# Parameter loads by rows, a weight block in eleven pieces, and norms between the down projections, in a one-layer encoder step on eight cores

### What is the reference?

```python
h = x + 0.5 * swiglu(rmsnorm(x, g_ffn1), w_ffn1_gu, w_ffn1_d)      # FFN 1, d_ff = 2816
z = rmsnorm(h, g_mix) @ w_in                                       # columns [u | q | k | v], 512 each
y_ssm = GLU(S5(u))            # 32 groups x 16, 64 complex states each; a_re, a_im, log_dt, b, c, d_skip, w_glu, b_glu
y_att = DiffAttn(q, k, v)     # 4 heads, ALiBi, block-causal; (softmax1 - lam * softmax2) v; running streams: 4096 cached keys
h = h + concat(y_ssm, y_att) @ w_out
h = h + CrossAttn(rmsnorm(h, g_cross), rmsnorm(mem))               # 256 memory tokens
x = h + 0.5 * swiglu(rmsnorm(h, g_ffn2), w_ffn2_gu, w_ffn2_d)      # FFN 2
y = rmsnorm(x, g_final)
lam = exp(sum(lambda_q[0]*lambda_k[0])) - exp(sum(lambda_q[1]*lambda_k[1])) + lam_init
```

### What does the change do?

1. Parameters: log_dt is loaded as 128 copies of its row of 32 (`dtraw`), ssm_d as 32 rows of 8 repeats of 16, b_glu as 4 rows of 128, lambda_q and lambda_k as a row each, the last four into `prm`, and PE's transposes turn them (70 rows). `sp_attn` is gone. The lambda matmul and its exps move to pairs 38 and 41.
2. wd[0] comes in 11 DMAs of two hidden chunks each, one after each pair of weight blocks from hp = 2 on, three after hp = 10, in both FFNs.
3. In both FFNs the norms of blocks 2, 3, 4 lie between the downs of si = 0: PE's part after downs 2, 6, 10, DVE's after 4, 8, 12. In FFN 1 the mixer's norms of blocks 0 and 1 lie between the downs of si = 1 (PE after 2, 6; DVE after 4, 8).
4. The mixer's other three norms have buffers of their own for squares (16 + 8) and the middle one a rate of its own. u goes by blocks: four chunks of blocks 0 and 1, then block 2, 3, 4, with four PSUM banks, and PE's norms after its tiles 2, 5, 7. DVE puts the first eight tiles, then both engines in turn. w_in's u block has a buffer of its own and is loaded when the last up is done; xnm is split in two.
5. The rotations start after u's first tile, with temporaries elsewhere; ScalarE waits for them in q's third chunk, as the temporaries lie in qT. Out's table reads the powers where they are (32 copies gone), T0 is cleared by a DMA from zeros in HBM on SP's queue.
6. `pool_attn` issues a key chunk ahead of the wait and the memset of ones; gate products come every sixth slot.

```diff
     def act_norm_rate(self, e, key, w):
         G = self.G
         G["n_mm"].wait_ge(e, (key, 7))
-        if self.act_norm_before is not None:
-            G["n_xn"].wait_ge(e, self.act_norm_before)
+        rs = self.norm_rs(key)
+        before = ("m", 1024) if key == ("m", 2048) else self.act_norm_before
+        if before is not None and rs is self.rs:
+            G["n_xn"].wait_ge(e, before)
...
-                if hp == (5 if f == 1 else 1) and si == 0:
+                if hp >= 2 and si == 0:
...
-                    e.dma_start(out=self.wd[0][:, :].rearrange("p (h n) -> p h n", n=512),
-                                in_=wdv[:, :, 0:512]).then_inc(G["d_wdA"].sem, G["d_wdA"].up(f))
+                    g = G["d_wdA"]
+                    for c in (hp - 2,) if hp < 10 else (8, 9, 10):
+                        e.dma_start(out=self.wd[0][:, c * 1024:(c + 1) * 1024].rearrange("p (h n) -> p h n", n=512),
+                                    in_=wdv[:, 2 * c:2 * c + 2, 0:512]).then_inc(g.sem, g.up((f, c)))
...
-            if si == 0:
-                for (b, c0, c1) in self.ffn_blocks(1):
-                    self.pe_norm(e, ("f", f, b), c1 - c0)
...
+                if si == 0 and n in (2, 6, 10):
+                    nb, n0, n1 = self.ffn_blocks(1)[n // 4]
+                    self.pe_norm(e, ("f", f, nb), n1 - n0)
+                if f == 1 and si == 1 and n in (2, 6):
+                    self.pe_norm(e, ("m", 512 * (n // 4)), 512)
...
     def pool_mix(self, e):
         G = self.G
+        G["f_up"].wait_ge(e, (1, 1, NHC - 1, 4))
+        self.pool_win(e, 0, 0)
         G["f_down"].wait_ge(e, (1, 1, 1, 4, 7))
-        self.pool_win(e, 0, 0)
         self.pool_win(e, 1, 1)
+        G["m_mm"].wait_ge(e, ("u", 0, 0))
+        self.pool_win(e, 0, 2)
         self.pool_s5_rotations(e)
-        G["m_mm"].wait_ge(e, ("u", 3, 2048))
-        self.pool_win(e, 0, 2)
...
     def act_mix(self, e):
         G = self.G
         G["f_res"].wait_ge(e, (1, 1, 4, 7))
-        for (c0, c1) in TB:
-            self.act_norm(e, ("m", c0), lambda kc: self.h(kc, c0, c1), c1 - c0)
+        h = lambda c0, c1: lambda kc: self.h(kc, c0, c1)
+        self.act_norm_squares(e, ("m", 1024), h(1024, 1536), 512)
+        self.act_norm_squares(e, ("m", 1536), h(1536, 2048), 512)
+        self.act_norm_rate(e, ("m", 1024), 512)
+        self.act_norm_squares(e, ("m", 2048), h(2048, T), 128)
+        self.act_norm_rate(e, ("m", 1536), 512)
+        self.act_norm_rate(e, ("m", 2048), 128)
...
     def dve_mix(self, e):
         G = self.G
         self.dve_lam(e)
-        G["f_down"].wait_ge(e, (1, 1, 1, 4, 7))
-        for (c0, c1) in TB:
-            self.dve_norm(e, ("m", c0), "g_mix", lambda kc: self.h(kc, c0, c1),
-                          lambda kc: self.fm(self.xnm, kc, c0, c1), c1 - c0)
+        self.dve_mix_u(e, 0, 4)
+        self.dve_mix_norm(e, 1024, 1536)
+        self.dve_mix_u(e, 4, 8)
+        self.dve_mix_norm(e, 1536, 2048)
+        self.dve_mix_u(e, 8, 12)
+        self.dve_mix_norm(e, 2048, T)
+        self.dve_mix_u(e, 12, 20)
         self.dve_s5_c(e)
-        self.dve_mix_pass(e, "u")
...
-        for gs in range(2):
-            src = bass.AP(tensor=W["ssm_log_dt"].tensor, offset=gs, ap=[[0, 64], [2, 16]])
-            e.dma_start(out=self.S("dt")[64 * gs:64 * gs + 64, :], in_=src, allow_slow_non_contiguous=True
-                        ).then_inc(g.sem, g.up(4 + gs))
-        g = G["d_dcol"]
-        for t in range(8):
-            e.dma_start(out=self.dcolB[16 * t:16 * t + 16, :],
-                        in_=W["ssm_d"].rearrange("(g h) -> h g", h=16), allow_slow_non_contiguous=True).then_inc(g.sem, g.up(t))
...
+        src = bass.AP(tensor=W["ssm_log_dt"].tensor, offset=0, ap=[[0, 128], [1, 32]])
+        e.dma_start(out=self.dtraw[:, :], in_=src).then_inc(g.sem, g.up(4))
+        src = bass.AP(tensor=W["ssm_d"].tensor, offset=0, ap=[[16, 32], [0, 8], [1, 16]])
+        e.dma_start(out=self.prm[32:64, 0:128].rearrange("p (t c) -> p t c", c=16), in_=src).then_inc(g.sem, g.up(5))
...
     def act_mix_pass(self, e, what, both):
...
+                if what == "q" and oc == 2 and c0 == 0:
+                    G["s_e"].wait_ge(e, "all")
...
     def sp_s5_u(self, e):
...
+        zero = bass.AP(tensor=self.alz.tensor, offset=0, ap=[[0, 128], [0, 2], [1, 2048]])
+        e.dma_start(out=self.T0[:, :].rearrange("p (a c) -> p a c", c=2048), in_=zero).then_inc(G["d_t0"].sem, G["d_t0"].up("zero"))
...
     def dve_s5_tables(self, e):
...
-        for k in range(1, 17):
-            for part in range(2):
-                x = e.tensor_copy(out=self.up[:, part * 256 + (k - 1) * 16:part * 256 + k * 16], in_=self.RP(part, k))
-        after(done(x))
...
-        e.memset(self.T0[:, :], 0.0).then_inc(G["s_tzero"].sem, G["s_tzero"].up("t0"))
...
-            if n > glu and gate < 32 and n % 3 == 0:
+            if n > glu and gate < 32 and n % 6 == 0:
                 self.dve_s5_glu(e, gate)
```

More of the change, by code:

```diff
@@ L219, in place @@
         self.U = at("s5U", 12992, 4 * T, BF16)
-        self.et = [at("s5et%d" % i, 8896 + 1024 * i, 1024) for i in range(2)]
+        self.et = [at("s5et%d" % i, 37184 + 1024 * i, 1024) for i in range(2)]
         self.E = at("s5E", 46016, 4096)
@@ L522, in dve_norm_x, with norm_rs @@
                       lambda kc: self.fm(self.xn, kc, c0, c1, SBS[0][1]), c1 - c0)
+    OWN = {("f", 1, 0), ("f", 1, 1), ("m", 1024), ("m", 1536), ("m", 2048)}
     def norm_sq(self, key, kc):
-        return self.sq8[key[2]][kc] if key in (("f", 1, 0), ("f", 1, 1)) else self.sq[kc % 2]
+        if key[0] == "f" and key in self.OWN:
+            return self.sq8[key[2]][kc]
+        if key in self.OWN:
+            return self.sqm[kc + 8 * (key[1] == 1536)] if key[1] < 2048 else self.sql[:, 128 * kc:128 * kc + 128]
+        return self.sq[kc % 2]
+    def norm_rs(self, key):
+        return self.rsm if key == ("m", 1536) else self.rs
     def act_norm(self, e, key, src, w):
@@ L535, in act_norm_squares @@
         G = self.G
-        own = key in (("f", 1, 0), ("f", 1, 1))
+        own = key in self.OWN
         for kc in range(KC):
@@ L575, in dve_norm @@
         for kc in range(KC):
-            e.scalar_tensor_tensor(out=dst(kc), in0=src(kc), scalar=self.gain(norm, kc), in1=self.rs[:, 0:w],
+            e.scalar_tensor_tensor(out=dst(kc), in0=src(kc), scalar=self.gain(norm, kc), in1=self.norm_rs(key)[:, 0:w],
                                    op0=ALU.mult, op1=ALU.mult).then_inc(G["n_xn"].sem, G["n_xn"].up((key, kc)))
@@ L791, in dve_ffn, with mix_tiles @@
                                        ).then_inc(G["f_res"].sem, G["f_res"].up((f, si, b, oc)))
+                if si == 0:
+                    self.dve_ffn_norm(e, f, n)
+                if f == 1 and si == 1 and n in (4, 8):
+                    self.dve_mix_norm(e, *TB[n // 4 - 1])
                 for i in self.y_after(f, si, n):
                     self.dve_y(e, i)
-    def mix_tiles(self):
+    def mix_tiles(self, what):
+        if what == "u":
+            return [(oc, c0, c1) for oc in range(4) for (c0, c1) in TB[:2]] + [(oc, c0, c1) for (c0, c1) in TB[2:] for oc in range(4)]
         return [(oc, c0, c1) for oc in range(4) for (c0, c1) in TB]
@@ L821, in pe_mix_pass @@
         G["d_wi%d" % slot].wait_ge(e, colblk)
-        tiles = self.mix_tiles()
-        wv = self.wi[slot][:, :].rearrange("p (k n) -> p k n", n=512)
+        tiles = self.mix_tiles(what)
+        wv = self.mix_w(colblk)[:, :].rearrange("p (k n) -> p k n", n=512)
+        ring = 4 if what == "u" else 2
         for n, (oc, c0, c1) in enumerate(tiles):
@@ L841, in mix_bank, with u_on_act @@
     def mix_bank(self, what, n):
-        return self.ps[(2 if what == "q" else 0) + n % 2]
+        return self.ps[n % 4 if what == "u" else (2 if what == "q" else 0) + n % 2]
+    def u_on_act(self, n):
+        return n >= 8 and n % 2 == 1
     def mix_src(self, what, n, w):
@@ L847, in mix_src, with dve_mix_u @@
         return self.mix_bank(what, n)[:, 0:w]
-    def dve_mix_pass(self, e, what):
+    def dve_mix_u(self, e, n0, n1):
         G = self.G
-        for n, (oc, c0, c1) in enumerate(self.mix_tiles()):
-            if n % 2 == 0:
+        what = "u"
+        for n, (oc, c0, c1) in enumerate(self.mix_tiles(what)):
+            if n0 <= n < n1 and not self.u_on_act(n):
                 G["m_mm"].wait_ge(e, (what, oc, c0))
@@ L1124, in act_s5_small @@
         if n == 35:
+            G["d_prm"].wait_ge(e, 8)
+            for gs in range(2):
+                x = e.activation(out=self.S("dt")[64 * gs:64 * gs + 64, :], in_=self.raw(self.dtraw, 64 * gs, 64, gs, [[2, 16]]), func=AF.Exp)
+            x.then_inc(G["s_a"].sem, G["s_a"].up("dt"))
+        if n == 41:
             self.act_lambda(e)
-            G["d_prm"].wait_ge(e, 5)
-            e.activation(out=self.S("dt"), in_=self.S("dt"), func=AF.Exp).then_inc(G["s_a"].sem, G["s_a"].up("dt"))
         if n == 62:
@@ L1738, in act_s5_glu @@
         G = self.G
```

(2 more changed lines are left out.)

146 lines of the change are left out of this document (80 added, 66 removed).

### What did one profiled run look like?

How to read it: one execution, slowest core, us unless ns; L and a number is a source line. 1 busy time by engine, 2 the same in 40 slices (tenths; PEclk the granted TensorE clock), 3 DMA queues, 4 the chain that set the end, 5 groups by cost and what they waited for, 6 DMA issues and landing times.

```text
span 2075.0 us, 33083 instructions; the slowest of 8 cores (2050.4 to 2075.0 us)
## 1 busy us (share of the span) xinstructions
PE 1806.1 (87%) x11902; PEld 963.6 (46%) x11902; DVE 784.8 (38%) x1853; ACT 626.0 (30%) x1266; POOL 195.1 (9%) x275
## 2 busy tenths in 40 slices
PE   7965989999987959988889886598899989999998
PEld 3432434555443434565677643143344434455555
DVE  4210231243125887743875431513342222122233
ACT  4110310211023222567678401516211130111122
POOL 3110100110003401110111000000001110011000
PEclk9987989999987979999899998599899989999999
DMA  7648812553033703794475407411327680144322
GB/s 158 112 53 96 111 27 81 67 77 42 1 42 127 106 3 121 163 187 71 62 104 73 174 20 132 72 21 21 41 33 105 78 121 1 21 62 64 49 82 92
DMA packets 196978, 159.40 MB, mean 77 GB/s; under 512 B 22624, under 2 KB 180480, under 8 KB 196292
## 3 DMA queue, kind: packets, MB, share of 16 engines
q0 software_dynamic: 152928, 92.01, 33.5%
q1 hardware_dynamic: 43892, 65.27, 11.1%
HBM read 210.64 MB, written 33.59 MB: 118 GB/s over the span
## 4 chain that ended last, share of the span: by engine, by line
PE 73%; DVE 10%; ACT 6%; issue 4%; DMA 4%; another core or an unknown queue 1%; DVEq 0%; SPq 0%; ACTq 0%; POOL 0%; POOLq 0%
PE pp L707 16%; PE pp L676 15%; PE pp L669 15%; PE pp L1817 6%; PE pp L935 3%; PE pp L2641 3%; PE pp L2230 2%; DVE s5xt L1331 2%; PE pp L2191 2%; PE pp L568 2%; ACT sq L542 2%; DMA wu<-w_ffn_gu 2%; PE pp L830 1%; DMA ktok<-ck 1%
## 5 line engine op out<-in xcount | busy, mean ns | idle before, releaser
L669 PE MATMUL pp<-xn,wg 128*128 128x512 bf16 (+1 forms) x1760 | 365.4, 349 | 37.8 <-DMA wg<-w_ffn_gu 33.4
L676 PE MATMUL pp<-xn,wu 128*128 128x512 bf16 (+1 forms) x1760 | 364.3, 350 | 12.3 <-DMA wu<-w_ffn_gu 12.3
L769 DVE TENSOR_TENSOR h<-pp,sg 128x512 bf16<-128x512 f32 (+1 forms) x220 | 134.6, 612 | 533.0 <-PE pp L676 507.1
L707 PE MATMUL pp<-h,wd 128*128 128x512 bf16 (+1 forms) x1760 | 330.5, 350 | 3.8 <-DVE hT L789 2.0
L727 ACT ACTIVATE sg<-pp 128x512 bf16<-128x512 f32 (+1 forms) x220 | 117.4, 533 | 541.8 <-PE pp L669 534.2
L669 PEld LDWEIGHTS pp<-xn,wg 128*128 128x128 bf16 x1760 | 159.7, 98 | 207.6 <-issue 47.6
L676 PEld LDWEIGHTS pp<-xn,wu 128*128 128x128 bf16 x1760 | 160.2, 98 | 182.2 <-issue 19.6
L707 PEld LDWEIGHTS pp<-h,wd 128*128 128x128 bf16 x1760 | 158.3, 98 | 170.8 <-issue 9.9
L2290 ACT ACTIVATE P<-pp 128x512 bf16<-128x512 f32 (+1 forms) x352 | 183.0, 586 | 68.0 <-PE pp L2191 34.7
L789 DVE SCALAR_TENSOR_TENSOR hT<-pp,hT 128x512 f32<-128x512 f32 (+1 forms) x80 | 48.5, 610 | 230.6 <-PE pp L707 230.6
L542 ACT ACTIVATE sq<-hT 128x512 bf16<-128x512 f32 (+1 forms) x160 | 81.2, 557 | 137.9 <-DVE hT L789 87.2
(11 more groups left out here) (312 smaller groups left out, 1867.1 us busy)
## 6 DMA issues: line engine op xcount, KB each, us to landing
wg<-w_ffn_gu POOLq DMA_DIRECT2D x44, 512.0 KB, 6.1
wu<-w_ffn_gu POOLq DMA_DIRECT2D x44, 512.0 KB, 8.0
wd<-w_ffn_d POOLq DMA_DIRECT2D x4, 2816.0 KB, 25.9
hT<-hsc SPq DMA_DIRECT2D x4, 2176.0 KB, 19.6
xstg<-xp SPq DMA_DIRECT2D x16, 512.0 KB, 5.6
ktok<-ck POOLq DMA_DIRECT2D x16, 512.0 KB, 9.1
vtc<-cv POOLq DMA_DIRECT2D x16, 512.0 KB, 6.5
yp<-yst SPq DMA_DIRECT2D x16, 512.0 KB, 2.6
```

Of the source, the lines that this page charges most:

```text
L669: m = e.matmul(pg[:, 0:w], lhsT=gv[:, kc, j * 128:(j + 1) * 128], rhs=self.fm(self.xn, kc, c0 - s0, c1 - s0, nc_), start=kc == 0, stop=kc ...
L676: m = e.matmul(pu[:, 0:w], lhsT=uv[:, kc, j * 128:(j + 1) * 128], rhs=self.fm(self.xn, kc, c0 - s0, c1 - s0, nc_), start=kc == 0, stop=kc ...
L707: m = e.matmul(pt[:, 0:w], lhsT=wv[:, hc, o * 128:(o + 1) * 128], rhs=self.fm(self.h1, hc, c0 - s0, c1 - s0, nc_), start=hc == 0, stop=hc ...
L769: e.tensor_tensor(out=self.fm(self.h1, hc, c0 - s0, c1 - s0, s1 - s0), in0=self.ps[2 * r + 1][:, 0:w], in1=self.sg[r][:, 0:w], op=ALU.mult ...
```

### How fast was the old version?

| | us |
|---|---|
| median of 3 runs | 2081.32 (2079.31 to 2084.42) |
| profiled execution | 2076.61 |
| its span on the slowest core (core 5), first to last instruction | 2075.0 |
| spans of the eight cores | 2050.4 to 2075.0 |
| PE busy | 1806.1 (87%) |
| DVE / ScalarE / POOL busy | 784.8 / 626.0 / 195.1 |

### What did the forecast say?

PE, busy 87% of the span, was taken as the bound, so only its standstills and half-clock time can be won. Gains 34 + 12 + 21 + 7 = 74 us gave 2002.6, plus 1.4 for the median: 2004 us, range 1984 to 2028.

### Faster or slower?

Change in run time: -4.1%.

The changed kernel takes **1995.45 us** (median, 1994.98 to 1997.24); the kernel before, beside it, 2080.32. The ratio is 0.9594, 95% interval 0.9573 to 0.9616. The predicted 2004 lies 9 us above, inside its range; the rival (c), 1995, names the time. The profiled execution took 1.6 us more than its span.

The account below looks back on a forecast made before the run.

Parts of the forecast that it names:

- rival (c): Mixer: norm instructions are not delayed by POOL's rotations; 9 us less than 2004, so 1995; chance 0.12.
- Part 1: FFN 1's early gate and up passes: row-wise parameters and w_down in pieces end PE's weight stall; 34 us, bounds 15 and 46.
- Which of the two causes hardly matters: Early weight stall: column-wise parameter loads or w_down's large block may cause it; both go, so the gain stands.
- 10.1 us of 13.8 are used and nothing is late: FFN 1 weight queue: gate block, up block and w_down piece fit within PE's work per pair of blocks.
- Part 2: Both FFNs: three norms moved between the downs cost 14.3 us, not 20.3; gain 6.0 per FFN, 12 us, bounds 4 and 18.
- Part 3: Mixer: S5's tables 32 us earlier, less 11 for two norms moved into FFN 1's downs; net 21 us, bounds 8 and 32.
- I take + 9.5: tables at D + 50.5: Mixer: POOL's rotations delay DVE's norms, so S5's tables start 50.5 us after the downs' end (D), not 41.
- Part 4: Attention: sparser gate products give 4 us, issuing the second key block earlier 3; gain 7 us.
- Downs beginning near 225 to 230: FFN 1: sign of a right forecast, the downs' start time in us, with three norms inside them.
- Rival (a): Early weight stall mostly stays, coming from eight cores reading weights at once; + 20 us, 2024; chance 0.12.
- (b): Mixer gives little: POOL excludes norms more, q is held up, tables start only at D + 65; 2022; chance 0.13.
- (d): FFN downs: PE's clock stays at half after a norm until the next; + 190 us, 2190; chance 0.02.

Follow-up runs that it names:

- part 1 alone: The kernel before with only the parameter loads by rows and w_down's first half in eleven pieces: ratio 0.9813, median 2042.4 us.
- the whole block alone: The changed kernel with w_down's first half in one transfer at its old place again: 2001.4 us, one execution, against 1995.3.

### Why was the prediction right or wrong, step by step?

**Part 1: right within what can be told.** 34 us predicted, 39 (30 to 48) measured for the part alone. On core 5 the stall and what hung on it were summed to 45.9 us; the downs start 44.9 us earlier there in part 1 alone and 45.5 in the changed kernel without the norms. "Core 6 sets the time at 2041" came out as 2042.6 on core 6, but by luck: the reason is the wait for a key block. "Which of the two causes hardly matters" held for the forecast; each alone would have left 6 to 19 us. Less right is "10.1 us of 13.8 are used and nothing is late": a piece lands 9.2 to 12.9 us after its issue (median, by core), and is issued 1.8 us behind the pair's first block, so 11 to 15 us go, and waits up to 3.0 us are left. Against the splitting spoke the Trainium skill, "DMA: Bandwidth & Descriptors", with batches of 1 MiB or more (section Bandwidth) and about 2 us per DMA (section on the anatomy of one DMA). With the pieces the longest wait of any core for a weight block ahead of the downs is 3.0 us (the prediction had named 2 as the sign), with the whole block alone it is 10.4: here the lateness of what stands behind a large block costs more than eleven issues.

**Part 2: right.** 6.0 us per FFN; undoing it cost 6.7 and 5.3 to 6.1, and against part 1 alone the table gives 4.9 and 5.9. The term 5.5 for a wide norm was 6.1 and 4.6, that of 3.3 for the narrow one 4.4, sum 15.1 for 14.3. The lower clock follows only the first and the third norm of a half, for some 3 us as taken.

**Part 3: the step that failed.** 21 us predicted; measured 30.7 against part 1 alone (the mixer is 40.7 us shorter, the downs ahead of it 10.0 longer), 28.9 against the kernel before (38.9 and 10.0). The term is "I take + 9.5: tables at D + 50.5", for POOL's rotations under the norms. The norms themselves lose 2.4 us to POOL, and the start of the tables hardly moves: without the rotations it is D + 38.9 in the mean core, with them D + 39.1, and no core gains more than 1.1. The prediction had priced a norm instruction (SCALAR_TENSOR_TENSOR) by the rows of the tables' operation (TENSOR_TENSOR), although it said itself that no row has the one beside POOL and named + 0 as the other bound. With + 0 its own chain gives tables at D + 41 and PE's second table group at D + 120.8; that group came at D + 121, 41 us earlier than before, where 32 were predicted. That is rival (c), 1995. That its number fits to half a microsecond is in part luck, as part 1 came out larger and the slowest core got less of the rest. Smaller misses lie behind: the start of the tables was 2 us earlier than D + 41 and the tables 2 us longer than the 79.8 taken; u ended at D + 34, not D + 46; q's wait was 7.7 us, not 3; PE waited 12.6 us for the tables, not 19. The two waits sum to 20.3 against 22, as they must while the tables bound. The cost of the two norms moved into the downs, 11, was 10.0. What each piece of this part gives by itself (u by blocks, the own squares, the copies and the memset that are gone) was not tried.

The rule cited from the Trainium skill, "SBUF — State Buffer" (such a DVE operation and a GpSimd operation that reads SBUF exclude each other for a whole instruction), fits the tables: a pair of 2.36 us beside POOL operations of 2.8 each takes 6.02, as if they took turns. On the first norm it shows on the other side, at POOL: a product pair of 128x16 takes 1.04 us beside it and 0.58 just before, while the norm loses 0.15. By the prediction's estimate of 0.35 to 0.7 us per instruction the three norms would have lost 12 us; they lost 2.4. That the eight instructions of a norm follow one another with no wait, while each step of the tables waits for the one before and so lets POOL in, would explain both; it was argued from the order, no run tried it, and the kind of instruction is a rival that no run rules out.

**Part 4: right in its sum, wrong in its split.** 7 us predicted, 8.1 measured, with 3.5 us of scatter in this stage, at whose low end the 294.7 lies. The gate products are all that shows (8.9 us when undone, 6 to 9 by the times, above the 4 taken), and the order of the key blocks shows nothing (3 taken).

**The rest.** "Downs beginning near 225 to 230" forgot that the norms leave this place: it is 271.0 - 45.9 on core 5, and part 1 alone has 226.1 there; the changed kernel has 200.6 to 210.0. Rival (a) fell with the waits on weights, (b) with the tables' start, (d) with the clock of 1.00 some 3.5 us behind a norm. By the ratios the first part and the others measured 39 and 47 us, against 34 and 40; in the mean core the others are 50.6, a difference to 47 that the intervals do not resolve.

### What carries over to other kernels?

When two engines hand a reduction over in steps of two buffers, look for memory that is written later anyway, here the place of the norm's own result: the handover, and the lower clock behind it, were worth 25.5 us in the stages of the mean core and 29 by the time, a third of what the whole change brought. An operation's delay beside another engine is to be priced by rows of the same operation, and only as far as it reaches the end of its stage: 2.4 us on the norms moved the tables by 1.1 at most. Where there are no such rows, the two bounds belong into two forecasts, not into a value between them. And a time that is that of the slowest of eight cores falls only to the next thing on which the cores differ, so each gain should be read in the mean core and in the slowest.
